# A hybrid decoder step: the paced second projection gives its normalization positions three times the token weight

## The chip, the cores and the metric

The kernel runs on one core of one Trainium2 chip. The metric is the device time of one execution in microseconds (us), the median of several runs. One further execution was profiled; its rows are the ones that are read here.

## The reference, cut to what matters

One decoder layer for 1024 prompt tokens and 8 x 4 sample tokens (1056 in all), fp32, width 1024:

```python
xn = rmsnorm(x, g_mix)
z = xn @ w_in                                  # 1024 -> 2560: xr, gate, q, k, v
xc = causal_conv(conv_in, conv_w, conv_b)
hs, h_last = rg_lru(xc, w_a, b_a, w_x, b_x, lru_lambda, h_prev)
y_rnn = hs * jax.nn.gelu(gate)
...                                            # dilated attention, merge, residual
qh = (xc @ w_query) ; s, ix = top_k(scores)    # PEER: 8 heads x 16 experts per token
u = expert_u[eid]
act = jax.nn.gelu(jnp.einsum('cd,ced->ce', xc, u))
x = x + jnp.einsum('ce,ced->cd', (g * act), expert_v[eid])
y = rmsnorm(x, g_final)
```

Every token picks 128 experts. Its PEER part reads 128 rows of `expert_u` and 128 rows of `expert_v`, each of 1024 fp32.

## The kernel before, in words

The prompt is cut into nine tiles: eight of 128 tokens and one of the 32 sample tokens. The first four tiles ("early") go through projection, attention and merge on their own. After that one long block runs everything else side by side: the **token stream**, which does the expert part of all 1056 tokens one token at a time, and, woven into it in one fixed order, the projection, attention and merge of the late five tiles (tiles 4 to 7 and the sample tile).

**The token stream** (class `Tokens`). A token step n does the following. GpSimd gathers the 128 `u` rows of token n into one of 8 slots (L1763, `u_rows`) and, in groups of four tokens, the 128 `v` rows of a token 16 places back into one of 8 slots (L1775, `v_rows`). A slot is gathered into again once its reader is done. TensorE broadcasts the token to all partitions in PSUM (two matmuls at L1838, `xb`, 2 slots). VectorE multiplies the `u` rows with it and sums (L1905, `dots`). Every fourth step TensorE weighs and sums four tokens' `v` rows (`combine`, L1857, `y_acc`). At the last of 16 tokens ScalarE does a gelu (L1872) and VectorE the weights (L1926). Once in 128 tokens a finished tile is added to its residual, normalized and stored (L1934, L1938, L1945, stores at L1796); for the first tile this is in steps 145 to 154.

**The pacing.** The late stages call `pace.pe(pe, m)`, `pace.act`, `pace.dve` and `pace.sp` after each of their positions m. Each engine then issues its part of the token steps up to `upto(m)`, which is computed in Python when the program is built; the engines' streams hold stage work and token work in one order that doesn't change while it runs. There is no pace on GpSimd, which only runs the gathers:

```python
return self.first + (self.last - self.first) * self.reached[m] // self.reached[-1]
```

`reached` is the running sum of the weights that `place` records. The late projection starts at token step 144 and ends at 240: 96 token steps are spread over its positions by their weights. The early projection and the early stages use `Still`, which issues no token step.

**The late projection** (`project`, five tiles, 544 tokens, so two chunks of 272 columns) has these positions in this order:
- `("N", k, x)`, two for each of five tiles: TensorE transposes half of the normalized tile (four transposes, L554), VectorE scales it into `xnT` (L731). The tile is loaded by `load_x` (L470), squared and summed by ScalarE (L614), its root taken (VectorE L723, ScalarE L620, VectorE L726) and normalized by ScalarE into the single buffer `xn` (L624).
- for each of four channel groups t, eight product positions (kinds x, g, q, k, two chunks each: 8 fp32 matmuls of 272 columns at L567, evicted by ScalarE at L632) and four gate positions (`G`, L578, evicted at L692). Between them VectorE does the convolution (L744, L748) and the scan of the group before (L779 to L800).
- for each tile a `V` position (8 matmuls of 512 columns, L587) and a `K` position (transposes, L594), and one last position `L`.

Order matters in `N`: TensorE does its transposes before the token steps of a position, VectorE does the token steps before its scaling; `root(k + 1)` stands behind the scaling of tile k on VectorE; ScalarE squares tile k + 1 before it normalizes tile k; and SyncE loads tile k + 2 only when tile k is normalized:

```python
for k in range(NT):            # VectorE
    root(k)
    for x in range(2):
        pace.dve(dve, at["N", k, x])
        turned(k, x)
```

All stages share two PSUM banks (`pair`).

Of the kernel before, what the change touches and what calls it, by code (L numbers as in the profile page):

```python
# [399 lines left out]
def project(nc, a, c, far, ctx, door, stage, tiles, take, banks, pace_of, masks, weights=None):  # L400
# [14 lines left out]
    def place(key, weight):  # L415
        at[key] = len(at)
        cost.append(weight)

    for k in range(NT):
        for x in range(2):  # L420
            place(("N", k, x), 2)
    for t in range(CC):
        for kind in KINDS:
            for ch in range(NCH):
# [1846 lines left out]
def program(nc, a):  # L2271
# [4 lines left out]
    with ExitStack() as ctx:  # L2276
# [12 lines left out]
        with ExitStack() as ctx2:  # L2289
            s2 = Shop(nc, ctx2, "early")  # L2290
            banks = [s2.ps(f"bank{i}", [P, HALF])[:] for i in range(6)]
            take_in = lambda held: lambda name, shape, dt=F32: held.enter_context(nc.sbuf_tensor(name, shape, dt))[:]
            weights = OutWeights(s2, a, take_in(ctx2))
            with ExitStack() as ctx3:
                masks = Masks(nc, c, far, s2, take_in(ctx3))
                alone(nc, lambda held: project(nc, a, c, far, held, Open(), "project_early", early, Arena(arena).take,
                                               banks + pair, still, masks, weights))
            yaT = s2.sb("yaT", [P, CC, WAVE * P])[:]

            def along(cost):  # L2300
                return Along(router, [0] * ALONG_FROM + cost[ALONG_FROM:], ALONG_STEPS)

            with ExitStack() as ctx3:
                alone(nc, lambda held: attend(nc, a, c, far, held, Open(), "attend_early", early, yaT, take_in(ctx3),
                                              banks + pair, still, router.load_weights))
            with ExitStack() as ctx3:
                alone(nc, lambda held: merge(nc, a, c, far, held, Open(), "merge_early", early, yaT, take_in(ctx3), banks, along,
                                             weights, lambda sp: router.load_tokens(sp, 0)))
# [19 lines left out]

        with ExitStack() as held:
            projection = project(nc, a, c, far, held, gates[1], "project_late", late + [PT], Arena(arena).take, pair, paced(0), None)  # L2330
            taken = Arena(arena)
            yaT = taken.take("yaT", [P, CC, (PT - WAVE) * P + NS])
# [107 lines left out]
```

How the kernel before makes its waits and increments, by code:

```python
        @block.sync  # L100
        def _(sp):
            rows = [(R_CONVW, a["conv_w"][0]), (R_CONVB, a["conv_b"]), (R_BA, a["b_a"]), (R_BX, a["b_x"]),
                    (R_LAM, a["lru_lambda"]), (R_GRNN, a["g_rnn_out"]), (R_GATT, a["g_attn_out"]),
                    (R_GMIX, a["g_mix"][0].rearrange("(r e) -> r e", e=DR)),
                    (R_GFFN, a["g_ffn"][0].rearrange("(r e) -> r e", e=DR)),
                    (R_SCONV, a["state_conv"][0].rearrange("b w e -> (b w) e")), (R_SH, a["state_h"][0])]
            for r, src in rows:
                sp.dma_start(table[r:r + src.shape[0], :], src).then_inc(rows_landed, 16)
            sp.wait_ge(zeroed, 1)
            for g, w in enumerate(("w_a", "w_x")):
                for half in range(2):
                    sp.dma_start(c.wgate[64 * half:64 * half + 64, g, :, 64 * half:64 * half + 64],
                                 a[w][0].rearrange("(t two) i o -> two i t o", two=2)[half]).then_inc(blocks_landed, 16)
            sp.wait_ge(blocks_landed, 64)
            sp.dma_start(far.wgate, c.wgate[:].rearrange("p g t i -> p (g t) i")).then_inc(gates_stored, 16)
            sp.wait_ge(gates_stored, 16)
# [1 line left out]
        @block.gpsimd  # L118
# [2 lines left out]
            nc.gpsimd.memset(c.ident[:], 0.0).then_inc(pool_step, 1)  # L121
            nc.gpsimd.memset(c.ones[:], 1.0).then_inc(pool_step, 1)
            pool.wait_ge(pool_step, 2)
            nc.gpsimd.affine_select(out=c.ident[:], in_=c.ident[:], compare_op=ALU.not_equal, fill=1.0, base=0,
```

## Time and profile before

| | |
|---|---|
| Time, median of 3 runs | 3574.01 us (3572.76 to 3575.27) |
| Profiled execution, its own time | 3568.44 us |
| Its span, first to last instruction | 3566.7 us |
| Mean granted TensorE clock | 0.759 of full speed |
| TensorE busy | 2315.3 us, 65% |
| VectorE busy | 2103.4 us, 59% |
| GpSimd busy | 2045.8 us, 57% |
| ScalarE busy | 502.1 us, 14% |
| DMA | 1262.72 MB, mean 354 GB/s |

Busy time is that of the whole span, and stages differ. Times in the rows are us from the start of the span. PE is TensorE, PEld its weight loads, DVE VectorE, ACT ScalarE, POOL GpSimd and SP SyncE. In the rows an fp32 matmul shows as two instructions, and the duration of a merged line of matmuls is from the first start to the last end.

### The profile page before, as it was taken

Reading aid. Unit: us, or ns where it says so; the run is one execution under the profiler, and the core shown is the slowest. Engines: PE = TensorE matmul, PEld = TensorE weight load, DVE = VectorE, ACT = ScalarE, POOL = GpSimd, SP = SyncE. Lnnn points to the kernel's source line nnn. Section 1 sums busy time; section 2 is a strip of 40 time slices with the busy share of each in tenths; the row PEclk is TensorE's granted clock in tenths of the full one; section 3 lists DMA queues with packets and bytes.
Section 4 is the critical chain, followed back from the end, with each engine's and each line's share of the span. In section 5 each row is a group of like instructions: output and inputs, shape, how many; then the busy total and the mean of one; then the engine's idle time right before and its main releaser. Section 6 shows DMA issues by size and latency. Waiting matters only on the chain.

```text
span 3566.7 us, 32409 instructions
## 1 busy us (share of the span) xinstructions
PE 2315.3 (65%) x10360; PEld 785.9 (22%) x10360; DVE 2103.4 (59%) x5357; ACT 502.1 (14%) x828; POOL 2045.8 (57%) x2134
## 2 busy tenths in 40 slices
PE   5978468756997677555976557546645665476453
PEld 2444222213552233211312112001100110011000
DVE  5243798884565666423566757645764585467542
ACT  1452111101221343111210000000000000000000
POOL 0000267774666565524565776776777677767773
PEclk9989778767998687765878678667866775687666
DMA  3452299999999999999999999999999999999996
GB/s 110 151 188 89 91 370 403 404 400 347 404 403 363 394 354 346 389 376 336 389 382 410 404 399 406 406 405 396 403 399 404 393 401 406 403 394 397 404 409 229
DMA packets 367861, 1262.72 MB, mean 354 GB/s; under 512 B 46586, under 2 KB 69498, under 8 KB 363340
## 3 DMA queue, kind: packets, MB, share of 16 engines
q0 software_dynamic: 304128, 1107.43, 79.8%
q1 hardware_dynamic: 63564, 153.23, 12.0%
q8 instruction: 83, 1.36, 0.2%
q14 instruction: 86, 0.70, 0.1%
HBM read 1226.27 MB, written 34.22 MB: 353 GB/s over the span
## 4 chain that ended last, share of the span: by engine, by line
DMA 28%; PE 23%; DVE 13%; POOL 11%; issue 10%; ACT 2%; SPq 0%; DVEq 0%; ACTq 0%; POOLq 0%
DMA v_rows<-expert_v,idx_v 24%; PE y_acc L1857 10%; POOL v_rows L1775 8%; DVE u_rows L1905 4%; POOL u_rows L1763 4%; PE pair L567 3%; PE pair L1507 2%; PE xb L1838 2%; PE pair L2032 1%; PE pair L587 1%; DMA arena<-cache_v_old 1%; PE pair L962 1%; DMA arena<-cache_kT 1%; PE pair L983 1%; DMA arena<-w_out 1%
## 5 line engine op out<-in xcount | busy, mean ns | idle before, releaser
L1905 DVE CUSTOM_DVE_ANT_0 u_rows<-u_rows,xb 128x1024 f32<-128x1024 f32 x1056 | 1262.7, 1215 | 1088.9 <-PE xb L1838 1055.3
L1763 POOL DMA_INDIRECT u_rows<-expert_u,idx_u x1056 | 1017.3, 963 | 632.6 <-DVE dots L1905 328.9
L1775 POOL DMA_INDIRECT v_rows<-expert_v,idx_v x1056 | 1009.2, 956 | 466.4 <-issue 298.8
L1857 PE MATMUL y_acc<-v_rows,w_row 128*32 128x512 f32 x4224 | 799.3, 896 | 518.1 <-DMA v_rows<-expert_v,idx_v 517.9
L1838 PE MATMUL xb<-parts,pick 48*128 48x512 bf16 x2112 | 474.0, 456 | 373.5 <-DVE dots L1905 373.1
L1857 PEld LDWEIGHTS y_acc<-v_rows,w_row 128*32 128x32 f32 x4224 | 145.3, 142 | 901.9 <-issue 470.5
L2032 PE MATMUL pair<-arena 128*128 128x512 f32 x576 | 320.7, 658 | 8.9 <-PEq L66 8.9
L1838 PEld LDWEIGHTS xb<-parts,pick 48*128 48x128 bf16 x2112 | 97.1, 97 | 994.6 <-DVE dots L1905 592.9
L1872 ACT ACTIVATE acts<-dots 128x16 f32<-128x16 f32 x66 | 14.3, 216 | 1361.8 <-DVE dots L1905 1361.7
L567 PE MATMUL pair<-arena 128*128 128x272 f32 (+1 forms) x576 | 157.7, 429 | 2.6 <-DVEq L736 1.7
L2032 PEld LDWEIGHTS pair<-arena 128*128 128x128 f32 x576 | 95.9, 197 | 132.3 <-issue 132.3
L567 PEld LDWEIGHTS pair<-arena 128*128 128x128 f32 x576 | 110.3, 196 | 47.5 <-issue 26.0
L1997 POOL IOTA opt_i<- 128x16 int32 x1 | 0.1, 147 | 199.3 <-POOLq L66 199.3
L1905 DVE DVE_READ_ACCUMULATOR2_ANT dots<- 128x1 f32 x1056 | 86.5, 82 | 0.0
L567 PE MATMUL bank<-arena 128*128 128x512 f32 x192 | 85.1, 604 | 0.8 <-DVEq L736 0.8
L1507 PE MATMUL pair<-arena 128*128 128x512 f32 (+1 forms) x160 | 79.3, 642 | 0.3 <-DVE arena L1645 0.3
L2062 ACT ACTIVATE arena<-pair 128x512 f32<-128x512 f32 x36 | 21.5, 596 | 405.4 <-PE pair L2032 405.4
L1745 POOL MEMSET pick<- 128x2048 bf16 x1 | 1.8, 1804 | 128.3 <-POOLq L66 128.3
L962 PE MATMUL pair<-arena 64*128 64x512 f32 (+3 forms) x128 | 56.9, 631 | 27.6 <-DVE arena L1068 27.6
L970 PE MATMUL pair<-ident,arena 128*128 128x128 f32 x208 | 43.1, 343 | 42.4 <-ACT arena L1028 31.9
L2049 PE MATMUL pair<-arena 128*128 128x128 f32 x288 | 44.4, 301 | 19.5 <-ACT arena L2065 19.5
L2143 DVE TENSOR_TENSOR arena<-arena 128x512 f32<-128x512 f32 x72 | 46.4, 685 | 6.6 <-PEq L66 6.3
(304 smaller groups left out, 2174.0 us busy)
## 6 DMA issues: line engine op xcount, KB each, us to landing
u_rows<-expert_u,idx_u POOLq DMA_INDIRECT x1056, 12.7
v_rows<-expert_v,idx_v POOLq DMA_INDIRECT x1056
arena<-w_in_tiles SPq DMA_DIRECT2D x32, 512.0 KB, 6.1
arena<-w_query_by_group SPq DMA_DIRECT2D x8, 2048.0 KB, 20.8
arena<-cache_kT SPq DMA_DIRECT2D x8, 1792.0 KB, 16.9
arena<-cache_v_near SPq DMA_DIRECT2D x8, 1024.0 KB, 9.7
parts<-x_parts SPq DMA_DIRECT2D x132, 48.0 KB, 5.2
arena<-x_prompt SPq DMA_DIRECT2D x12, 512.0 KB, 6.7
```

What stands on the lines that cost most here:

```text
L567: last = nc.tensor.matmul(ring.bank(n)[:, 0:hi - lo], w[:, use % 3, k * P:(k + 1) * P], xnT[:, k, lo:hi], start=(k == 0), stop=(k == KC - 1))
L962: nc.tensor.matmul(ring.bank(n)[:, 0:hi - lo], qT[rows, p % 2, q:q + P], kT[rows, p % 2, lo:hi], start=True, stop=True).then_inc(ring.made, 1)
L970: last = nc.tensor.transpose(ring.bank(n)[:, b:b + P], held(d, h)[:, lo + b:lo + b + P], c.ident[:])
L1507: last = nc.tensor.matmul(ring.bank(n)[0:rows, :], y_of(k, g, j), w_of(g)[:, j, half * HALF:(half + 1) * HALF], start=(j == 0), stop=(j == ...
L1763: nc.gpsimd.indirect_dma_start(self.u_rows[:, n % U_SLOTS, :], None, a["expert_u"][0], bass.IndirectOffsetOnAxis(ap=self.idx_u[(b + 1) % 2 ...
L1775: nc.gpsimd.indirect_dma_start(self.v_rows[:, n % V_SLOTS, :], None, a["expert_v"][0], bass.IndirectOffsetOnAxis(ap=self.idx_v[b % 2][:, a ...
L1838: last = nc.tensor.matmul(self.xb[:, n % XB_SLOTS, half * HALF:(half + 1) * HALF], self.pick[rows, t, :], self.parts[rows, sub % PARTS, :] ...
L1857: last = nc.tensor.matmul(self.acc[g * BAND:(g + 1) * BAND, half:half + HALF], self.w_row[:, b % 2, lo:lo + BAND], self.v_rows[:, (TB * b ...
L1905: nc.vector.tensor_tensor_reduce(out=self.u_rows[:, n % U_SLOTS, :], in0=self.u_rows[:, n % U_SLOTS, :], in1=self.xb[:, n % XB_SLOTS, :], ...
L2032: last = self.nc.tensor.matmul(self.qp, self.xt[:, part, :], self.w[:, g * KC + part, :], start=(part == 0), stop=(part == KC - 1))
L2049: last = self.nc.tensor.matmul(self.tp[:, n, :], self.qT[:, n, :], self.keyT[:, 4 * g + n, :], start=True, stop=True)
L2143: self.nc.vector.tensor_tensor(h4, h4, av.unsqueeze(2).to_broadcast((P, 2, TOPK, TOPK)), ALU.mult).then_inc(self.step, 1)
```

## The change

One weight changes. A position `N` gets weight 6 instead of 2; all others keep theirs (product 5, `G` 2, `V` 6, `K` 2, `L` 2). The sum of weights goes from 254 to 294, and the 96 token steps are spread anew. No instruction is added or removed; only the order in which an engine issues stage work and token steps between steps 144 and 240 changes. The early projection calls the same function but isn't paced.

```diff
     for k in range(NT):
         for x in range(2):
-            place(("N", k, x), 2)
+            place(("N", k, x), 6)
     for t in range(CC):
         for kind in KINDS:
             for ch in range(NCH):
```

## Rows read from the trace of the kernel before

**Rows 1.** The page: GB/s in 40 slices, the gather queue, the costliest group.

```profile
GB/s 110 151 188 89 91 370 403 404 400 347 404 403 363 394 354 346 389 376 336 389 382 410 404 399 406 406 405 396 403 399 404 393 401 406 403 394 397 404 409 229
...
q0 software_dynamic: 304128, 1107.43, 79.8%
...
L1905 DVE CUSTOM_DVE_ANT_0 u_rows<-u_rows,xb 128x1024 f32<-128x1024 f32 x1056 | 1262.7, 1215 | 1088.9 <-PE xb L1838 1055.3
```

**Rows 2.** Busy time by stage, all engines; the header names the columns.

```profile
core 0: us, PE busy (x) PEld busy (x) DVE busy (x) ACT busy (x) POOL busy (x), PEclk, DMA share, GB/s
...
815.00:860.00 45.00, 18.42 (x86) 8.12 (x86) 18.32 (x39) 14.79 (x25) 18.15 (x19) 0.58 1.00 376
860.00:912.00 52.00, 50.25 (x253) 29.89 (x253) 25.78 (x53) 7.45 (x15) 30.44 (x32) 0.96 0.87 322
912.00:966.00 54.00, 46.81 (x237) 28.08 (x236) 34.05 (x73) 12.56 (x21) 37.41 (x39) 0.97 1.03 409
...
1024.00:1083.00 59.00, 50.45 (x250) 29.07 (x252) 35.30 (x75) 16.15 (x25) 37.20 (x40) 0.91 1.02 402
1083.00:1135.00 52.00, 49.84 (x196) 18.52 (x192) 26.33 (x51) 12.06 (x15) 28.95 (x31) 1.00 0.91 331
1135.00:1240.00 105.00, 70.57 (x335) 23.40 (x329) 63.81 (x153) 27.59 (x39) 66.40 (x70) 0.69 1.03 399
```

**Rows 3.** The same stages, instructions on `dots` alone: DVE's count is the tokens.

```profile
815.00:860.00 45.00, 0.58 (x7) 0.21 (x1) 0.58 1.00 376
...
1083.00:1135.00 52.00, 1.14 (x14) 0.00 (x0) 1.00 0.91 331
```

**Rows 4.** Busy time in three shorter stretches, all engines, columns as in rows 2.

```profile
838.00:862.00 24.00, 11.96 (x52) 6.40 (x53) 10.10 (x22) 4.98 (x8) 8.48 (x8) 0.57 0.96 333
862.00:880.00 18.00, 18.00 (x92) 10.71 (x92) 6.65 (x13) 1.19 (x3) 8.43 (x9) 0.94 0.62 208
...
1083.00:1114.00 31.00, 30.36 (x119) 11.97 (x112) 13.00 (x22) 9.59 (x12) 14.88 (x17) 1.00 0.84 286
```

**Rows 5.** Waits of PE in 815:860, 912:1083, 1135:1240: us, times, longest.

```profile
PE pair L554 <- ACT arena L624: 23.6, 5, 8.0
...
PE pair L578 <- ACT arena L692: 16.5, 3, 6.8
...
PE y_acc L1857 <- DMA v_rows<-expert_v,idx_v: 9.4, 2, 7.9
```

**Rows 6.** Timeline of the normalization positions: start us, us, engine, line.

```profile
816.43 3.64 PE L1857 MATMUL y_acc<-v_rows,w_row 128*32 128x512 f32 x16 [3.31 <-DMA v_rows<-expert_v,idx_v]
...
829.91 1.12 PE L554 MATMUL pair<-ident,arena 128*128 128x128 f32 x4 [8.00 <-ACT arena L624]
830.96 0.61 PE L1838 MATMUL xb<-parts,pick 48*128 48x512 bf16 x2
...
836.74 1.06 ACT L614 ACTIVATE arena<-arena 128x1024 f32<-128x1024 f32 x1 [1.47 <-DMA arena<-x_prompt]
...
838.21 1.15 ACT L624 ACTIVATE arena<-arena 128x1024 f32<-128x1024 f32 x1 [0.23 <-DVE arena L726]
...
853.06 1.28 DVE L1945 SCALAR_TENSOR_TENSOR y_out<-y_out,y_stat,gfin 128x1024 f32<-128x1024 f32 x1
854.26 0.68 DVE L731 TENSOR_TENSOR arena<-pair,g_mix_T 128x512 f32<-128x512 f32 x1
...
856.89 1.06 PE L554 MATMUL pair<-ident,arena 32*128 32x32 f32 x8 [6.19 <-ACT arena L624]
...
860.19 2.18 PE L567 MATMUL pair<-arena 128*128 128x272 f32 x4 [1.70 <-DVEq L736]
```

**Rows 7.** Timeline of PE in the first products, columns as in rows 6.

```profile
868.57 3.93 PE L567 MATMUL pair<-arena 128*128 128x272 f32 x16
...
877.16 1.92 PE L1857 MATMUL y_acc<-v_rows,w_row 128*32 128x512 f32 x16
879.02 0.39 PE L1838 MATMUL xb<-parts,pick 48*128 48x512 bf16 x2
...
890.10 1.18 PE L567 MATMUL pair<-arena 128*128 128x272 f32 x4
```

## The prediction, made before the changed kernel ran

> **What bounds the kernel now.** I read the page first. From the tenth slice on, DMA moves 346 to 410 GB/s, and the second half stays near 404 [rows 1]. So the kernel as a whole is a stream of gathers: 1107.43 MB over 2112 gathers is 0.524 MB each, two per token, and at 409 GB/s (the rate of the fullest stages in [rows 2]) a token costs 2.56 us of DMA. Time can be won or lost only where DMA isn't full, and the question for each stage is who keeps it from being full.
>
> Second, the stages of the late projection, token steps 144 to 240 [rows 2]. The normalization positions take 815 to 860, the four channel groups 860 to 1083, the `V` and `K` positions 1083 to 1135. TensorE is busy 50.25 of 52 us in the first group, 46.81 of 54 and 50.45 of 59 in others, and 49.84 of 52 in `V`. In normalization it is busy 18.42 of 45, at a granted clock of 0.58. DMA is at 376 GB/s there, at 402 to 409 in the later groups, and at 322 and 331 in the first group and in `V`.
>
> Third, the shorter stretches [rows 4]. They place DMA's idle time: with 409 as full, 838 to 862 loses 24 x (1 - 333/409) = 4.5 us, 862 to 880 loses 18 x (1 - 208/409) = 8.8, and 1083 to 1114 loses 31 x (1 - 286/409) = 9.3. The counts say why [rows 3]: in 45 us of normalization only 7 tokens are consumed, where DMA could feed 17, so all 16 slots fill up and the gathers stop.
>
> Fourth, the waits [rows 5]. TensorE waits 23.6 us in normalization, for ScalarE's normalized tile, and 16.5 us in the groups, for the gate evictions behind the scan. From the second normalization position to the end of the projection no engine waits for a gather. The next long one is after 1135: 9.4 us for `v` rows. So this stretch goes at the pace of the engines' own order, while the gathers run up to 16 slots ahead; from about 1150 on DMA sets the time again. A microsecond lost in the engines' order is lost at the end, unless the slots are fuller when the projection ends.
>
> **The change, part by part.** Nothing is added or removed, so it is all a matter of where tokens go. By the pacing formula, before: normalization 7 tokens, the four groups 18, 18, 18, 19, `V`/`K` 15, `L` 1. After, with 60 of 294 on normalization: 19, then 16, 15, 16, 16, then 13 and 1. So 12 tokens move into normalization: 10 out of the groups, 2 out of `V`/`K`.
>
> *What 12 tokens cost in normalization.* Two tokens now stand in each position (one in the very first). A full tile now, by the timeline [rows 6]: at 829.88 the load of the next tile starts, it lands at 836.74 (6.9 us), is squared, and the tile before it is normalized at 838.21, done at 839.4. That is 9.5 us per tile, set by the load. With four tokens in a tile another chain is longer. Within each of tiles 1, 2 and 3, TensorE does four transposes (1.12 at the low clock), the broadcast of one token (0.61), four tokens' combine (3.64), the next broadcast (0.61). The combine falls there because steps 147, 151, 155 and 159 stand first in tiles 1, 2, 3 and 4. VectorE then does the second dot (1.22 [rows 1]), a scaling (0.68), two more dots (2.43), and the second scaling; from the start of that scaling to the next tile's transposes is 856.89 - 854.26 = 2.63 us. With 0.3 for hand-overs, an estimate, the sum is 13.2 us. At the high clock the transposes take half, a broadcast 0.39 and the combine 1.92 [rows 7]: 10.5 us.
>
> Laid out in time: the first tile has no combine and stays bound by the load; tile 1 starts at about 830.6 (829.91 before). Tile 1 also carries the finished tile's last step (1.28, L1945, with its reciprocal 1.5): 14.7 us. Tiles 2 and 3: 13.2 each. The sample tile with four tokens and small scalings to the first product: 10.1. That ends at 881.8 at the low clock. At the high clock it is 12.0 + 21.0 + 8.0, so 871.6. Before it was 860.19 [rows 6]. So 12 tokens cost +21.6 or +11.4 us. Which clock? TensorE would be busy some 8 of 13 us. The nearest row with a like share is 1135 to 1240, busy 67% at a granted clock of 0.69 [rows 2], that is, 38% of the time at the high one. I take 21.6 - 0.38 x 10.2 = **+17.7 us**. DMA doesn't bind this: from 816.4 to the last of these steps it must land 27 gathers (14.2 MB) and some 2.3 MB of tiles, stores and parts, 40 us at 409 GB/s, so done by 857. The gathers then refill the slots by about 880, as now.
>
> The row with the low clock stands at 0.58 while TensorE does transposes and little else [rows 2]. The Trainium skill's page "TensorE: Matmul & The Clock Gate", in its part on PE-mode transpose, says that transposes don't count as activity for the clock; by it the stretch would stay at the low clock and the term would be 21.6. The same page's section on loop structure says that long waits between matmuls bring the clock down; filling them with tokens would by it raise the clock, and the term would be nearer 11.4.
>
> *What 12 tokens fewer save in the groups and `V`.* In a product run without waits [rows 7], four positions take 890.10 - 868.57 = 21.5 us, with eight tokens' broadcasts and two combines between; four products are 15.7. A token thus costs 5.8 / 8 = 0.73 us of TensorE. Where TensorE waits for VectorE (some 12% of the groups' time by [rows 2]), a token costs a dot, 1.2. So 12 x (0.88 x 0.73 + 0.12 x 1.2) = **-9.4 us**. The bounds are 12 x 0.73 = 8.8 and, if each token stood in VectorE's way, 14.6. The gate waits themselves (16.5 us [rows 5]) come from the scan and stay.
>
> *Fuller slots at the end.* `V` and `K` have two tokens fewer, 2.1 MB or 5.1 us of DMA, in a stretch 1.6 us shorter: 3.5 us that the gathers could run ahead. The slots are full anyway until about 1114, 31 of 52 us [rows 4], so I take **-1.4 us**, with bounds 0 and -3.5. It is paid back in the wait for `v` rows behind 1135 [rows 5].
>
> The loads for SyncE: in the new order its store and residual load (eight issues, about 4 us of queue) come ahead of the sample tile's load. That load is small and its tile has 11 us or more of slack; zero. If the cover went, it would cost up to 4 us at one place. The weight loads have a whole product position of lead and stay hidden.
>
> Sum: 17.7 - 9.4 - 1.4 = **+6.9 us** on the profiled execution's own time of 3568.4 (span 3566.7), so 3575.3. The median of the runs is 5.6 us above that execution, so I predict **3581** for the median. By the bounds it is 11.4 - 14.6 - 3.5 = -6.7 to 21.6 - 8.8 = +12.8.
>
> **The rivals.**
> - *The normalization stretch stays at the low clock* (slower). Then +21.6, -8.8 and nothing of the rest: +12.8, 3587. For it: 0.58 now with TensorE 41% busy, and its work cut into short pieces. Against it: 0.69 in the attention stage. It decides from a granted clock under about 0.62 between 815 and the first product.
> - *The price is the same in both places* (no change). The tokens fill TensorE's 23.6 us of waiting, the clock goes to the high level, and 11.4 - 9.4 - 1.4 = +0.6: 3575. For it: those waits are real and there are five of them. Against it: the chain runs through VectorE and ScalarE in turn, with pauses for TensorE in every tile.
> - *The idle DMA is won back* (faster). If a token fewer in a product saved its DMA price of 2.56 us and not 0.73, the change would be 17.7 - 12 x 2.56 = -13, 3561; it equals the 4.5 + 8.8 us of idle DMA at 838 to 880. For it: DMA stands at 402 to 409 GB/s in the later groups, so it is nearly their bound too. Against it: no wait for a gather there, and TensorE 86 to 97% busy. It decides if the groups after the first take 48 us and not some 54.
> - *Normalization becomes bound by DMA*: excluded by 857 against 872.
>
> **How the numbers follow.** A change under 0.2% (7.1 us) can't be told from none. My sum as it stands has 0.40, the low clock 0.25, the equal price 0.22, the won-back DMA 0.10, and 0.03 is for what I don't see. My own case lies on the bound, and its terms are more likely short of it than past it: 0.23 for the same, 0.17 for slower. With the equal price (0.21 same) the same is 0.44; slower is 0.25 + 0.17, rounded up to 0.43; faster is 0.13. The range goes from the lower bound of the sum, 3567, to 3588, a little past the low-clock case; it leaves out most of the faster case and the far ends.
>
> **What the changed profile would show.** 19 tokens between 815 and the first product, which starts at 872 to 882 (879 by my sum). TensorE about 60% busy there, granted clock 0.6 to 0.75. Tile to tile 11 to 15 us in place of 9.5. No hole in DMA near 862 to 874. In its place DMA at some 360 to 380 GB/s in the groups, each 2 to 3 us shorter than now, so 52 to 57. `V` 50 us. The wait for `v` rows behind the projection a little shorter, and all later stages shifted as a whole. I am wrong if the normalization tiles take under 10 us with four tokens in them, if the groups shorten by more than 4 us each, or if the stages after the projection absorb or add more than 3 us.

## The result, and the profile after

The changed kernel takes 3581.21 us (median of 13 runs, 3572.23 to 3587.56); the kernel before took 3573.99 us (13 runs, 3569.31 to 3576.11) beside it. The ratio is 1.0021, with a 95% interval of 1.0013 to 1.0030: slower by 7 us, 0.2%. Two later series gave 1.0022 (1.0013 to 1.0031) and 1.0025 (1.0009 to 1.0040). Four executions of the later series took 3746 to 7428 us, far from all others; the ratios leave them out. The forecast was 3581, with slower and no change nearly even.

The profiled execution of the changed kernel was the fastest of its 13: 3572.23 us, span 3570.4. So its stages are read one by one here, and its end is not. Busy time by stage, columns as in [rows 2], with the stage edges where this run has them:

```profile
core 0: us, PE busy (x) PEld busy (x) DVE busy (x) ACT busy (x) POOL busy (x), PEclk, DMA share, GB/s
815.00:860.00 45.00, 21.53 (x112) 7.36 (x116) 22.96 (x47) 13.65 (x23) 27.65 (x29) 0.73 1.03 389
860.00:879.00 19.00, 10.33 (x51) 2.93 (x44) 10.53 (x21) 2.85 (x4) 11.78 (x14) 0.59 1.03 406
879.00:927.00 48.00, 47.65 (x234) 29.10 (x235) 23.59 (x49) 6.41 (x14) 28.81 (x31) 0.97 1.02 409
...
982.00:1038.00 56.00, 48.40 (x235) 29.42 (x234) 30.70 (x67) 14.73 (x23) 31.41 (x32) 0.93 0.95 355
1038.00:1093.00 55.00, 47.20 (x232) 28.25 (x231) 30.80 (x65) 13.86 (x21) 28.77 (x30) 0.93 0.90 325
1093.00:1145.00 52.00, 50.48 (x186) 18.73 (x184) 25.28 (x51) 11.29 (x14) 24.81 (x27) 0.96 0.87 321
```

The normalization lasts until 879 where it lasted until 860. Its DMA is full now (389 and 406 GB/s, was 376 with a hole to 208 behind it [rows 2, 4]). The hole has moved: groups three and four are at 355 and 325 GB/s, where they were at 408 and 402. With fewer tokens consumed there, DMA is in part idle.

The tokens, from the instructions on `dots` (answers to [rows 3]): 13 + 7 = 20 between 815 and 879, where it was 7 until 860. One of the 20 is the last before the stage, so the normalization has 19.

```profile
815.00:860.00 45.00, 1.07 (x13) 0.22 (x1) 0.73 1.03 389
860.00:879.00 19.00, 0.58 (x7) 0.22 (x1) 0.59 1.03 406
```

The timeline of TensorE in the normalization (answers to [rows 6]), with the first product as its last line:

```profile
830.64 1.12 PE L554 MATMUL pair<-ident,arena 128*128 128x128 f32 x4 [6.62 <-ACT arena L624]
832.23 2.80 PE L1857 MATMUL y_acc<-v_rows,w_row 128*32 128x512 f32 x16
835.28 0.66 PE L554 MATMUL pair<-ident,arena 128*128 128x128 f32 x4
843.92 1.12 PE L554 MATMUL pair<-ident,arena 128*128 128x128 f32 x4 [6.75 <-ACT arena L624]
845.51 2.98 PE L1857 MATMUL y_acc<-v_rows,w_row 128*32 128x512 f32 x16
...
856.28 1.12 PE L554 MATMUL pair<-ident,arena 128*128 128x128 f32 x4 [5.64 <-ACT arena L624]
857.87 3.63 PE L1857 MATMUL y_acc<-v_rows,w_row 128*32 128x512 f32 x16
...
868.98 0.63 PE L554 MATMUL pair<-ident,arena 32*128 32x32 f32 x4 [5.33 <-ACT arena L624]
870.08 3.64 PE L1857 MATMUL y_acc<-v_rows,w_row 128*32 128x512 f32 x16
...
878.79 5.42 PE L567 MATMUL pair<-arena 128*128 128x272 f32 x16 [2.48 <-DVEq L736]
```

Tiles 1 to 4 start at 830.64, 843.92, 856.28 and 868.98: 13.3, 12.4 and 12.7 us apart, where 9.5 was the load's pace ([rows 6]). The pattern is the one laid out beforehand: first transposes, combine, second transposes, then a wait for ScalarE's L624. That wait is as long as before in sum, though the load is no longer what is late:

```profile
PE pair L554 <- ACT arena L624: 24.8, 5, 6.8
PE y_acc L1857 <- DMA v_rows<-expert_v,idx_v: 3.4, 1, 3.4
```

And the groups with their waits (answer to [rows 5]; 878 to 1094):

```profile
PE pair L578 <- ACT arena L692: 17.8, 4, 6.3
...
PE y_acc L1857 <- DMA v_rows<-expert_v,idx_v: 1.4, 1, 1.4
```

The scan's wait is still there, and one short wait for gathers has come, in the second group.

### The profile page after: what moved, and what is told of

It reads as the page before. It is cut to its first block, busy times and chain, and to the rows that moved or that the text cites. A ratio compares the mean times of both kernels' runs of the same rounds, so it can differ in the third digit from the quotient of the medians.

```text
span 3570.4 us, 32409 instructions
## 1 busy us (share of the span) xinstructions
PE 2312.2 (65%) x10360; PEld 784.1 (22%) x10360; DVE 2103.0 (59%) x5357; ACT 502.8 (14%) x828; POOL 2044.5 (57%) x2134
## 4 chain that ended last, share of the span: by engine, by line
DMA 28%; PE 24%; POOL 13%; DVE 12%; issue 10%; ACT 2%; SPq 0%; DVEq 0%; ACTq 0%; POOLq 0%
DMA v_rows<-expert_v,idx_v 25%; PE y_acc L1857 10%; POOL v_rows L1775 8%; POOL u_rows L1763 4%; DVE u_rows L1905 4%; PE pair L567 3%; PE xb L1838 2%; PE pair L1507 2%; PE pair L2032 2%; PE pair L587 1%; DMA arena<-cache_kT 1%; DMA arena<-cache_v_old 1%; PE pair L962 1%; PE pair L970 1%; PE pair L983 1%
## 5 line engine op out<-in xcount | busy, mean ns | idle before, releaser
L1872 ACT ACTIVATE acts<-dots 128x16 f32<-128x16 f32 x66 | 14.2, 216 | 1379.0 <-DVE dots L1905 1378.9
L567 PEld LDWEIGHTS pair<-arena 128*128 128x128 f32 x576 | 109.3, 194 | 50.4 <-issue 28.7
L2143 DVE TENSOR_TENSOR arena<-arena 128x512 f32<-128x512 f32 x72 | 46.4, 686 | 6.6 <-PEq L66 6.3
## 6 DMA issues: line engine op xcount, KB each, us to landing
u_rows<-expert_u,idx_u POOLq DMA_INDIRECT x1056, 12.9
```

What stands on the lines that cost most here:

```text
L567: last = nc.tensor.matmul(ring.bank(n)[:, 0:hi - lo], w[:, use % 3, k * P:(k + 1) * P], xnT[:, k, lo:hi], start=(k == 0), stop=(k == KC - 1))
L2143: self.nc.vector.tensor_tensor(h4, h4, av.unsqueeze(2).to_broadcast((P, 2, TOPK, TOPK)), ALU.mult).then_inc(self.step, 1)
```

## The experiments

In all the runs below, stages are compared from a run's own first normalization transposes (820.5 us in the kernel before), since the start of the stage lies up to 5.8 us apart between runs. "N" is from there to the first product, "groups" from there to the first `V` position. All are differences of first starts in the timelines of TensorE; the ratios compare with the kernel before on the same chip and in the same series, where its median was 3573.99 us at first and 3573.91, 3573.24 and 3572.50 later. Medians of different rows are therefore compared through their ratios.

| kernel | N, us | groups, us | sum | median, us | ratio (95%) |
|---|---|---|---|---|---|
| weight 1 | 35.9 | 230.8 | 266.7 | 3580.74 | 1.0025 (1.0016 to 1.0034) |
| weight 2 (before) | 39.7 | 223.4 | 263.1 | 3573.99 | |
| weight 2, again | 39.4 | 223.4 | 262.8 | 3573.03 | 1.0002 (0.9991 to 1.0012) |
| weight 2, loads early | 33.9 | 223.3 | 257.2 | 3572.37 | 0.9993 (0.9984 to 1.0001) |
| weight 3 | 41.6 | 222.2 | 263.8 | 3573.14 | 1.0001 (0.9992 to 1.0010) |
| weight 4 | 47.6 | 216.1 | 263.7 | 3571.47 | 0.9992 (0.9983 to 1.0002) |
| weight 4, loads early | 46.4 | 216.7 | 263.1 | 3575.50 | 1.0004 (0.9995 to 1.0014) |
| weight 6 (changed) | 57.5 | 214.6 | 272.2 | 3581.21 | 1.0021 (1.0013 to 1.0030) |
| weight 6, again | 57.8 | 214.5 | 272.3 | 3582.74 | 1.0022 (1.0013 to 1.0031) |
| weight 6, third | 60.5 | 214.7 | 275.2 | 3582.15 | 1.0025 (1.0009 to 1.0040) |
| weight 6, loads early | 58.1 | 214.5 | 272.6 | 3584.90 | 1.0026 (1.0014 to 1.0039) |
| weight 6, early root | 54.4 | 217.9 | 272.3 | 3582.29 | 1.0026 (1.0017 to 1.0035) |
| weight 6, early root and loads | 51.7 | 217.5 | 269.2 | 3582.53 | 1.0021 (1.0011 to 1.0031) |

**How much a profile tells.** Both kernels were run again without an edit.

> The changed kernel once more (weight 6), for a second profile. By the recorded sum: first product some 18 us later than before, each tile of the normalization 12 to 13.5 us, the start of the V positions 9 to 10 us later, and all of it still there at the last instruction: 3581 us, +7. The first profile had lost 5 of its 9 us between 1700 and 1820, in the merge stage: if that is a property of the changed order, this profile shows it too (V start +9, end +4); if it is chance, the shift at the end stays near that at the V start.

> The kernel before once more, for a second profile: its first had an own time 5.6 us under the median of the runs. My theory: the stretch up to the V positions repeats within 0.5 us (263 us from the first transposes to the first V), and what differs by up to 6 us lies in the sample and merge stages, 1386 to 1903. Rival: the stretch of the projection itself varies by 3 us or more from run to run, and then the differences that are read there between the weights mean little.

> The changed kernel, third profile: up to V as the other two within 0.5 us (272.3 us from the first transposes), the first product at 57.7 us, and at the end the shift of V (9 to 11 us) unless the merge stage runs through at the high clock as in its first profile.

The kernel before repeats the projection within 0.3 us. Its second profile is 3.9 us longer at the end, and all of the difference comes after the projection, 3.2 of it before the merge's products. The changed kernel's second profile keeps its shift to the end: counted from the first transposes, its first `V` is 9.3 us late and the end of the span 10.8 behind the first profile of the kernel before, 6.9 behind the second. The 5 us that its first profile won back in the merge stage came in none of the other profiles, so they are chance and not the changed order. The merge's products (the row gives the shortest, median and longest in ns, then the first and the last start) took 1823.7 - 1706.4 = 117.3 us there, none of them wholly at the low clock (919 ns at most, against 1222); in the second profile they took 124.6, in the third 124.7, and in both profiles of the kernel before 122.6. First profile, then second:

```profile
L1507 PE MATMUL pair<-arena x160: 589/592/919, 1706.4 to 1823.7; 128*128 128x512 f32 x128, 128*32 128x512 f32 x32
```

```profile
L1507 PE MATMUL pair<-arena x160: 592/592/1222, 1707.8 to 1832.4; 128*128 128x512 f32 x128, 128*32 128x512 f32 x32
```

The third profile missed its expectation in the normalization: 60.5 us, not 57.7. Two causes show in its rows. ScalarE's square of tile 1 waits 1.2 us for that tile's load, so tile 1 starts 10.6 us behind the first transposes and not 9.4:

```profile
828.39 1.06 ACT L614 ACTIVATE arena<-arena 128x1024 f32<-128x1024 f32 x1 [1.19 <-DMA arena<-x_prompt]
```

And each combine is at the low clock:

```profile
832.65 3.64 PE L1857 MATMUL y_acc<-v_rows,w_row 128*32 128x512 f32 x16
...
846.99 3.59 PE L1857 MATMUL y_acc<-v_rows,w_row 128*32 128x512 f32 x16
...
859.82 3.65 PE L1857 MATMUL y_acc<-v_rows,w_row 128*32 128x512 f32 x16
...
872.27 3.64 PE L1857 MATMUL y_acc<-v_rows,w_row 128*32 128x512 f32 x16
```

The sum of the four is 14.5 us against 13.1 in the first profile, which is half of the 3 us (the late load is 1.2 of the rest), and the clock of the stretch is lower (0.64, first line: third profile, 821 to 879) than in the first profile (0.70, second fence):

```profile
821.00:879.00 58.00, 29.66 (x139) 9.15 (x138) 30.43 (x59) 11.59 (x19) 31.69 (x35) 0.64 1.01 376
```

```profile
821.00:879.00 58.00, 28.49 (x143) 9.70 (x144) 32.30 (x63) 11.57 (x20) 34.74 (x38) 0.70 1.03 394
```

So the same kernel costs +17.9, +18.2 or +20.9 us in N, by its clock and by one late load. The clock is the term that the low-clock rival was about.

The third profile missed at the end too. Its first `V` is 12.1 us late, and the end of its span 18.2 us behind the first profile of the kernel before and 14.2 behind the second, where 9 to 11 were expected. In the first profile of the changed kernel it is 3.0 us late and 0.9 early. So what comes after the first `V` differs by 12 us among the three profiles of one kernel.

**Other weights.** The edit is the one number in `place(("N", k, x), 2)`.

> Weight 1: 3 tokens in the normalization instead of 7. My theory: the tiles are bound by their loads at 9.5 us, so the normalization stays within 2 us of before, and 4 tokens more in the groups cost 4 x 0.73 = 3 us: +1 to +3, 3575 to 3577. Rival, every token moved out of the normalization saves what it costs to move one in (0.6 us net): -2.4, 3571.6.

> Weight 3: 10 tokens in the normalization. From the measured neighbours (weight 2 at 0, weight 4 at -2.4 us in the medians and +0.7 at the V positions in the profile): normalization +3 to +5, groups -3 to -5, 3570 to 3574. Rival, a price per moved token that is the same everywhere (weight 6: +0.6 each): +2, 3576.

> Weight 4: 14 tokens in the normalization instead of 7 (19 with weight 6). My theory (a tile is bound by its load at 9.5 us until the chain transposes, broadcast, combine, dots, scaling, root is longer): normalization +6 to +9 us, groups and V -7 x 0.79 = -5.5 us, so +0.5 to +3.5: 3575 to 3577. Rival, every moved token costs the same 0.6 us: +4.2, 3578. Rival, the idle DMA of 862 to 880 is won back as long as the normalization isn't overfilled: under 3570.

The tokens in N are 3, 7, 10, 14 and 19 for weights 1, 2, 3, 4 and 6. N took 35.9, 39.7, 41.6, 47.6 and 57.5 us: 0.9 us a token from 3 to 7, 0.6 to 10, 1.5 to 14 and 2.0 to 19 (2.6 by the third profile; weights 1, 3 and 4 have one profile each). The groups hold 76, 73, 70, 67 and 63 tokens and took 230.8, 223.4, 222.2, 216.1 and 214.6 us: 2.5 us a token, then 0.4, 2.0 and 0.4. In N the price rises; in the groups it jumps, and is high on the crowded side. The sum has a flat floor from weight 2 to 4 and rises on both sides. Weight 4 came out as expected in N (+7.9) and better in the groups (-7.3 for an expected -5); its total of 3571.47 lies under the 3575 to 3577 expected, and its gain of 0.08% isn't clear of none. Weight 3 met its expected time, but not the way there: N took 1.9 us more (3 to 5 expected) and the groups 1.2 less (3 to 5 expected). Weight 1 missed: I had allowed 3 us for its fuller groups, and they took 7.4. These are its waits in 911 to 1088. The kernel before has the first two there as well (16.5 and 5.0 us), and the third not at all:

```profile
PE pair L578 <- ACT arena L692: 15.2, 3, 6.2
PE xb L1838 <- DVE dots L1905: 5.3, 6, 1.8
PE y_acc L1857 <- DMA v_rows<-expert_v,idx_v: 4.8, 2, 3.8
```

With 19 tokens in each group the gathers become late, and a token there costs more than TensorE's time. The kernel before, at 402 to 409 GB/s in its later groups [rows 2], has no such wait and stands, by these rates, just short of that point. Why the price jumps between weights 2, 3 and 4, where gathers are hardly waited for (1.1 us with weight 3), these runs don't settle. The rows narrow it down: from weight 3 to 4 the waits stay alike, and TensorE's busy time in the groups falls from 200.4 to 194.3 us, 3.4 of it in the products, whose number is the same. That points to which instructions fall into the low-clock stretch behind each wait, but no run sets it apart.

**What sets a tile: the loads.** Four tiles' loads are issued at the start; tiles 2 and 3 go to buffers that aren't used yet.

```diff
+    XB = 4 if not first else 2
...
+    spare = [x_in[:, 0, :], x_in[:, 1, :]] + [x.rearrange("p a n -> p (a n)")[:, 0:D] for x in (xr, gate) if not first]
+    xbuf = lambda k: spare[k % XB]
...
-        load_x(0)
-        load_x(1)
+        for k in range(min(XB, NT)):
+            load_x(k)
```

> Weight 6, and four tiles' loads issued at the start of the stage, into buffers that the stage uses only later (tiles 2 and 3 in xr and gate), so that no normalization waits for a load. My theory: with weight 6 the chain of transposes, dots, scaling and root sets a tile, not the load: 0 to -2 us against weight 6, 3579 to 3581. Rival, the load still sets it: 3 tiles x 3 us less, 3572.

> The kernel before (weight 2) with four tiles' loads issued at the start. My theory: there the load sets the tile (9.5 us; the chain without it 8), so the first product comes 3 to 5 us earlier; the groups stay, their DMA is full (408 GB/s), so part comes back: 3570 to 3573. Rival, the load isn't what sets the tile: 0, 3574.

> Weight 4 and four tiles' loads issued at the start. With weight 2 the early loads brought the first product 5.8 us forward, less 5 us by which the stage started later; with weight 6 nothing. In weight 4 the tiles took 9.4, 10.8, 10.2 and 9.0 us, so two of four are near the load: first product 2 to 3 us earlier from the first transposes, and the 2.6 us of the two loads that now stand ahead are lost at the start: 3570 to 3573, no gain over weight 4. Rival, the loads hide at the start and the gain stays: 3567 or less.

With weight 6 it changed nothing: tiles and first product lie within 0.6 us of the first profile with the same weight and within 0.3 of the second, so no load sets them there. The median of 3584.90 lies above the 3579 to 3581 expected, its ratio in line with weight 6 alone. With weight 2 it took 5.8 us out of N (3 to 5 expected), so there the load did. Little of it shows at the end: the stage starts 5.2 us later, the first `V` only 0.7 us earlier in the span, and the ratio of 0.9993 isn't clear of none. (The four kernels with early loads, where two more loads stand ahead of the gathers, begin the stage at 823.6 to 826.2 us, all others at 820.5 to 822.7.) With weight 4, N was 1.2 us shorter, under the 2 to 3 expected, and the median 3575.50, above the 3570 to 3573 expected: no gain, as forecast.

**What sets a tile: the root behind the tokens.** ScalarE's and VectorE's root of tile k + 1 moves ahead of the second position's tokens. VectorE's part of the edit:

```diff
         for k in range(NT):
-            root(k)
+            if first or k == 0:
+                root(k)
             for x in range(2):
                 pace.dve(dve, at["N", k, x])
                 turned(k, x)
+                if not first and x == 0 and k + 1 < NT:
+                    root(k + 1)
```

> Weight 6, and the root of tile k + 1 taken right behind the first scaling of tile k on VectorE and right behind tile k's normalization on ScalarE, so that normalizing tile k + 1 waits for TensorE's second transposes alone and no longer for two more dots and a scaling. My theory (that chain sets the tile at 12.4 to 13.3 us): tiles of about 10 us, set by the load and by TensorE's own work, first product 7 to 9 us earlier than with weight 6, and at the end 3573 to 3576. Rival, TensorE at the low clock sets the tile (combine, transposes, broadcasts): under 2 us, 3580.

> The run above, and four tiles' loads issued at the start. Loads alone gave nothing with weight 6. My theory: with the root out of the chain the load (9.5 us from tile to tile) is next, so now it gives 1 to 3 us more: first product 9 to 11 us earlier than with weight 6, 3571 to 3574. Rival, VectorE and TensorE work sets it: nothing against the run above.

The chain was what set the tiles, but not all of it could be had. The root alone took 3.2 us out of N (7 to 9 expected); with the loads it was 5.8 (9 to 11 expected). These are single profiles, and three of one kernel lay 3 us apart; but the combines took 13.1 us with the early root as in the first profile, and the tiles say where the time went. With the early root, tile 2 comes 10.3 us after tile 1 where it was 13.3, as the theory had it, and tile 3 15.4 us after tile 2 where it was 12.4. It waits for ScalarE's square of the sample tile, and that for the sample tile's load, issued at 845.5 behind four stores and four residual loads:

```profile
854.77 1.05 ACT L614 ACTIVATE arena<-arena 32x1024 f32<-32x1024 f32 x1 [5.87 <-DMA arena<-x_sample]
```

With the loads early as well, these two tiles take 9.6 and 9.5 us, so the loads now counted, 2.7 us in N, as the theory had it and the rival not. Then gathers were late. Waits of TensorE in 815 to 877 with both edits, against 3.4 us once in the changed kernel:

```profile
PE pair L557 <- ACT arena L632: 14.8, 5, 6.5
PE y_acc L1870 <- DMA v_rows<-expert_v,idx_v: 6.9, 3, 3.3
PE xb L1851 <- DVE dots L1918: 4.8, 7, 1.2
```

The wait for ScalarE fell from 24.8 to 14.8 us. And what the root edit won in N the groups gave back, 217.9 us against 214.6, with this wait for gathers in them in place of 1.4 us, which is the whole difference (876 to 1095, root edit alone):

```profile
PE y_acc L1867 <- DMA v_rows<-expert_v,idx_v: 4.7, 3, 1.7
```

With both edits the sum is 3.0 us shorter, but the stage starts 2.4 us later. Nothing was left in the medians: 3582.29 and 3582.53, where 3573 to 3576 and 3571 to 3574 were expected.

Weight 4 with both edits, for which 3564 to 3567 us was expected, has no time: in that order the kernel comes to a deadlock. ScalarE waits for VectorE's statistics of tile 2 ahead of its square for the finished tile (L1876), and VectorE waits for that square before it comes to those statistics. So whether a moderate weight with a shorter chain would gain stays open.

## Why the prediction was right, point by point

- *Tokens.* 19, 16, 15, 16, 16, 13 and 1 come from the formula; the counts of `dots` by stage agree within one.
- *Normalization, +17.7.* Measured +17.9, +18.2 and +20.9 in three profiles. The steps: tile 1 at 830.6 (830.64); tiles of 14.7, 13.2, 13.2 us at the low clock and 12.0, 10.5, 10.5 at the high one (13.3, 12.4, 12.7); then 10.1 or 8.0 to the first product (9.8). The root chain and the clock's mix make up nearly all of it. Early loads leaving it unchanged and an early root shortening tile 2 by 3.0 us show the chain. Two of its premises were off and cost nothing. The first tile was said to stay bound by its load. In the first profile ScalarE squares tile 1 at 827.97, right behind the finished tile's square (L1876), and with the loads early the tile takes 9.3 us all the same. Only in the third profile does the load set it. And the clock came from a stretch with TensorE 67% busy, since 8 of 13 us were expected here; it was 28.5 of 58, 49%, and the granted clock came out at 0.70 (0.69 forecast) even so, which is luck. The two bounds, +11.4 and +21.6, hold all three profiles. The third, with all its combines at the low clock, comes near the low-clock rival, with 1.2 us of it from the late load; the rival's sign, a clock under about 0.62, didn't come (0.64). The Trainium skill's page "TensorE: Matmul & The Clock Gate" says under PE-mode transpose that the full clock doesn't engage for transposes. Here the second transposes of each pair ran in 0.66 us against 1.12 for the first, so they do run at the high level when a combine has gone before them; whether they count as activity no run here can tell.
- *The sample tile's load, slack 11 us or more.* The slack was gone. The load was issued at 844.13, behind the store and the residual load, and since ScalarE squares this tile before it takes tile 3's root, it was needed by about 853.4. It landed at 853.6:

```profile
853.61 1.05 ACT L614 ACTIVATE arena<-arena 32x1024 f32<-32x1024 f32 x1 [9.73 <-DMA arena<-x_sample]
```

ScalarE took up tile 3's root at 854.66, 0.2 us after VectorE's part of it (L723) was done. The term of zero held by that margin, and with the early root the same load cost tile 3 some 6 us (15.4 us against 9.5 with the loads early), at the one place that the prediction priced at up to 4.
- *Groups, ten tokens fewer.* The sum gave 10 x 0.79 = -7.9. Measured 223.4 to 214.6, -8.8. But the flat price of 0.73 to 1.2 us a token is wrong as a rule. It fits the mean of ten tokens (0.88) and none of its parts: 0.4, 2.0 and 0.4 us a token from weight 2 to 3, 3 to 4 and 4 to 6, and 2.5 from 1 to 2, where gathers are late.
- *`V` and `K`, two tokens fewer, and fuller slots: -1.6 and -1.4.* Neither came: from the first `V` to the last position (L602) it is 50.4 us where it was 50.1. After the last wait for the scan TensorE starts at the low clock: two gate matmuls take 1.27 us, where the ones before the wait take 0.73 (1082.95 in the changed kernel). In the kernel before (first fence) a combine came next and took the low clock upon itself, and `V` ran in 7.13 us. In the changed one (second fence) `V` comes right behind the gate positions and takes 8.82 (9.00 and 9.06 in the other two profiles):

```profile
1079.02 1.27 PE L578 MATMUL pair<-arena 128*128 128x272 f32 x2
...
1080.77 2.89 PE L1857 MATMUL y_acc<-v_rows,w_row 128*32 128x512 f32 x16
1083.58 7.13 PE L587 MATMUL pair<-arena 128*128 128x512 f32 x16
```

```profile
1091.69 1.27 PE L578 MATMUL pair<-arena 128*128 128x272 f32 x2
1092.89 0.61 PE L1838 MATMUL xb<-parts,pick 48*128 48x512 bf16 x2
1093.43 8.82 PE L587 MATMUL pair<-arena 128*128 128x512 f32 x16
```

For fuller slots: in the chains that ended last, the gather of `v` rows right after the projection takes 12.9 us where it took 12.8, and TensorE's wait for them in 1130 to 1180 is 9.8 us where it was 9.4. So 3 us of saving failed, and 0.9 us more in the groups made up for part of it.
- *The idle DMA isn't won back.* It moved, as forecast, from 862 to 880 into the later groups, where 355 and 325 GB/s are a little lower than the 360 to 380 that I gave. TensorE's and VectorE's order keeps the pace there.
- *Equal price, no change.* It failed on the chain and on the clock: TensorE's wait for ScalarE stayed (24.8 us, it was 23.6), and the mean clock rose from 0.58 to 0.70 and not to the high level. With weight 3 or 4, where fewer tokens have to pass through the chain, no change is what was measured.
- *No wait for a gather in the stretch* was nearly so: 3.4 us at its very start (the kernel before has 3.3) and 1.4 us in the second group. The margin was thinner than my sum of 40 us against some 56 made it: 3 us off the chain brought the gathers' waits, since tokens must land one by one and not only in total.
- *All kept to the end.* Profile by profile this can't be read better than to some 12 us: the three profiles stand 9.1, 9.3 and 12.1 us late at the first `V` and 3.0, 10.8 and 18.2 at the end. The medians of the three series say 7 to 10, so in the mean the shift of the projection is kept.

The total of -9.4 - 1.4 + 17.7 = +6.9 met a measured +7.2, by +17.9 (or more), -8.8 and about 0 in the profiles, +9, and runs whose later stages scatter by 5 us and more. The agreement to a microsecond is partly luck.

## What to carry to other kernels

When a weight moves one stream's steps among another's positions, ask what each place has left besides idle time: here the normalization had idle TensorE, VectorE and DMA, and yet four tokens in a tile cost 2 us apiece at the margin, because they stood between one tile's scaling and the next tile's root. Lay the positions out in order with the durations at either clock; that gave the tile times to within a microsecond or so. A flat price per step held here only as the mean of ten steps: measure two more weights before believing a slope, and look for the next bound (here the gathers) on both sides of a flat floor.

## What the runs showed of the hardware that was not expected

The granted clock of one and the same instruction stream differs from run to run: 0.70 and 0.64 in 821 to 879 of the changed kernel, in its first and third profile, with combines of 2.80 to 3.65 us. Of the 3.0 us between these profiles the combines account for 1.5 and a late load for 1.2. The kernel before, whose normalization waits for loads, repeats the whole projection to 0.3 us in 263.
